# Expert sums of every block in four column quads with one join each, expert weights in two activations, gates from tanh, one root for two heads, and stages at other steps

**Trace summary.** How to read it: one execution, slowest core, us unless ns; L and a number is a source line. 1 busy time by engine, 2 the same in 40 slices (tenths; PEclk the granted TensorE clock), 3 DMA queues, 4 the chain that set the end, 5 groups by cost and what they waited for, 6 DMA issues and landing times.

```text
span 1146.0 us, 12350 instructions; the slowest of 8 cores (1123.2 to 1146.0 us)
## 1 busy us (share of the span) xinstructions
PE 742.6 (65%) x4226; PEld 292.9 (26%) x4226; DVE 650.0 (57%) x1545; ACT 521.6 (46%) x1297; POOL 287.4 (25%) x263
## 2 busy tenths in 40 slices
PE   4968964579665886578666563687688755753333
PEld 3856742123211221122111110122222212320000
DVE  3737124764968554865485221685554687468434
ACT  3745233565546642665265321344335445455223
POOL 0000001123332332243323121333233333224440
PEclk9988985799998899899978676999889977665555
DMA  7564400968888899789968899999988989799995
GB/s 203 166 212 152 180 18 19 311 238 282 288 266 289 268 321 335 254 268 318 351 239 274 313 309 329 338 336 337 336 305 285 337 291 326 266 333 319 327 344 217
DMA packets 45037, 312.24 MB, mean 272 GB/s; under 512 B 5416, under 2 KB 6312, under 8 KB 11440
## 3 DMA queue, kind: packets, MB, share of 16 engines
q0 software_dynamic: 36864, 268.45, 68.3%
q1 hardware_dynamic: 8112, 43.02, 11.8%
HBM read 311.19 MB, written 0.26 MB: 272 GB/s over the span
## 4 chain that ended last, share of the span: by engine, by line
PE 30%; DVE 24%; DMA 24%; ACT 17%; issue 4%; SPq 0%; POOL 0%; POOLq 0%; DVEq 0%; ACTq 0%
DMA ring<-in_pk_uv,ew_eidx 20%; PE accA L706 8%; DVE ring L1262 7%; PE accB L706 4%; DMA da_w<-in_da_w 4%; ACT L1036 2%; PE cb L626 2%; ACT ew_diag L1043 2%; ACT ew_hw L1038 2%; PE accB L651 2%; PE accA L701 2%; ACT ew_hg L1036 1%; PE cb L583 1%; ACT ew_xrep L1027 1%; DVE da_nmax L1297 1%
## 5 line engine op out<-in xcount | busy, mean ns | idle before, releaser
L513 POOL DMA_INDIRECT ring<-in_pk_uv,ew_eidx x256 | 286.6, 1119 | 836.9 <-PE accA L706 372.7
L1262 DVE SCALAR_TENSOR_TENSOR ring<-ring,ew_xrep 128x1024 f32<-128x1024 f32 x256 | 310.9, 1223 | 253.0 <-DMA ring<-in_pk_uv,ew_eidx 250.8
L706 PE MATMUL accA<-ring,ew_diag 128*32 128x512 f32 x512 | 278.5, 679 | 184.6 <-ACT ew_diag L1043 183.5
L1036 ACT ACTIVATE ew_hg<-ew_h 128x1 f32<-128x1 f32 x256 | 51.4, 201 | 369.9 <-DVE ring L1262 369.1
L706 PE MATMUL accB<-ring,ew_diag 128*32 128x512 f32 x256 | 132.1, 648 | 53.5 <-ACT ew_diag L1043 53.4
L706 PEld LDWEIGHTS accA<-ring,ew_diag 128*32 128x32 f32 x512 | 51.7, 118 | 365.9 <-ACT ew_diag L1043 236.6
L701 PE MATMUL accA<-ring,ew_diag 128*32 128x256 f32 x512 | 64.6, 587 | 104.9 <-ACT ew_diag L1043 103.7
L1043 ACT ACTIVATE ew_diag<-sel,ew_hw 128x32 f32<-128x32 f32 x256 | 82.2, 321 | 8.4
L1038 ACT ACTIVATE ew_hw<-ew_gates,ew_hg 128x1 f32<-128x1 f32 x256 | 75.4, 294 | 8.3
L1036 ACT ACT_TABLE_LOAD x47 | 60.3, 1283 | 5.9 <-DVE ring L1262 5.1
L706 PEld LDWEIGHTS accB<-ring,ew_diag 128*32 128x32 f32 x256 | 25.2, 114 | 141.4 <-ACT ew_diag L1043 89.2
(11 more groups left out here) (225 smaller groups left out, 1087.9 us busy)
## 6 DMA issues: line engine op xcount, KB each, us to landing
da_w<-in_da_w SPq DMA_DIRECT2D x24, 512.0 KB, 4.0
ew_sw_w<-in_sw_w SPq DMA_DIRECT2D x1, 5120.0 KB, 24.6
da_wo<-in_da_w_o SPq DMA_DIRECT2D x1, 4096.0 KB, 19.0
ring<-in_pk_uv,ew_eidx POOLq DMA_INDIRECT x256
ew_wo<-in_sw_w_o SPq DMA_DIRECT2D x1, 4096.0 KB, 23.6
ew_wq<-in_pk_wq SPq DMA_DIRECT2D x1, 4096.0 KB
ew_wq<-in_pk_wq SPq DMA_DIRECT2D x1, 3072.0 KB, 11.5
da_x_stage<-in_x_t SPq DMA_DIRECT2D x4, 512.0 KB, 9.1
```

What stands on the lines that cost most here:

```text
L513: pool.indirect_dma_start(out=ring[s % RING], out_offset=None, in_=a[f"pk_uv{int(m >= BLOCKS0)}"], in_offset=bass.IndirectOffsetOnAxis(ap= ...
L706: last = pe.matmul(acc[part, half], diag[:, s % 4], ring[s % RING][:, D + half * 512:D + (half + 1) * 512], start=(k == 0), stop=(k == STE ...
L1036: act.activation(hg[:, m % 2, at], h[:, m % 2, at], ACT.Gelu).then_inc(gelu_done, 1)
L1262: dve.scalar_tensor_tensor(out=u, in0=u, scalar=1.0, in1=xrep[:, b], op0=ALU.mult, op1=ALU.mult, accum_out=h[:, b, k:k + 1]).then_inc(dot_ ...
```

**Timings so far.**

- three runs: 1150.87, 1155.28, 1164.65 us
- median: 1155.28 us
- the profiled execution: 1147.89 us
- its span on the slowest core (core 1): 1146.0 us
- spans of the eight cores: 1123.2 to 1146.0 us
- PE, DVE, ACT, POOL busy: 742.6, 650.0, 521.6, 287.4 us
- ACT table loads ahead of `ew_hg`: 47, 60.3 us
- read from HBM: 311.19 MB, 272 GB/s over the span

**Computes.**

```python
def one_block(xb):
    q = (xb @ w_query).reshape(Tb, PK_HEADS, 2, PK_KEY_DIM // 2)
    sc = jnp.einsum('thcd,hcnd->thcn', q, sub_keys)
    s1, i1 = lax.top_k(sc[:, :, 0], K)
    s2, i2 = lax.top_k(sc[:, :, 1], K)
    cand = (s1[..., :, None] + s2[..., None, :]).reshape(Tb, PK_HEADS, K * K)
    cidx = (i1[..., :, None] * PK_N_KEYS + i2[..., None, :]).reshape(Tb, PK_HEADS, K * K)
    top_s, pos = lax.top_k(cand, K)
    eidx = jnp.take_along_axis(cidx, pos, axis=-1)
    g = jax.nn.softmax(top_s, axis=-1)
    hval = jax.nn.gelu(jnp.einsum('thkd,td->thk', u_emb[eidx], xb), approximate=False)
    w = (g * hval).astype(xb.dtype)
    return jnp.einsum('thk,thkd->td', w, v_emb[eidx])
```

**Patch.** Six things change.

1. `sum_experts` uses the quads for all blocks, in bank m % 2 of `accA`. Each block has a `join_sums` on ACT and an `add_sums` on DVE; for blocks 0 to 3 these come at steps 1 and 2 of the next block (`sum_plan`), for blocks 4 and 5 at step 0 of `own_block_plan`, ahead of `root` and `moments`. `accB` is no longer summed into.
2. `weigh` is a Gelu of `sel * h` into a 128x32 tile and a Copy of that scaled by the gate.
3. `route_exp` is a tanh of half the argument. DVE forms exp from it, (1 + t)/(1 - t), in part 5, and sums in the same instruction.
4. `head_moment`, `head_root` and `head_norm` run once for both units of a block.
5. The stages of a unit stand further apart, with other steps in `UNITS_AT`, and `turn_out`, `copy_out` and `mix` move to `first_norm_plan`.
6. Routing of block 1 starts at step 25 of block 0, its second half at block 1; routing of blocks 2 and 3 starts at steps 14 and 6. Some stages of the own blocks move by one step.

```diff
             def sum_experts(m, k):
-                _, acc, part = block_rows(m)
                 s = m * STEPS + k
                 if k == 0 and m == 0:
                     pe.wait_ge(v_out, 2 * NT)
-                if k == 0 and m == A_BLOCKS:
-                    pe.wait_ge(rq0_out, BLOCKS0)
-                if k == 0 and m == BLOCKS0:
-                    pe.wait_ge(sum_done, 1)
+                if k == 0 and m >= 2:
+                    pe.wait_ge(joined, m - 1)
                 pe.wait_ge(diag_ready, s + 1)
...
-                for half in range(2):
-                    last = pe.matmul(acc[part, half], diag[:, s % 4],
-                                     ring[s % RING][:, D + half * 512:D + (half + 1) * 512],
-                                     start=(k == 0), stop=(k == STEPS - 1))
-                last.then_inc(pv_done, 1)
+                for quad, cols in zip(QUAD, QCOLS):
+                    pe.matmul(accA[quad, m % 2, 0:D // QUARTERS], diag[:, s % 4],
+                              ring[s % RING][:, D:][:, cols], start=(k == 0), stop=(k == STEPS - 1)
+                              ).then_inc(pv_done, 1)
...
+                act.wait_ge(dot_done, s + 1)
+                if s >= 4:
+                    act.wait_ge(pv_done, sums_done(s - 3))
+                act.activation(spread[:, s % 4], sel[:], ACT.Gelu, scale=h[:, m % 2, at]).then_inc(gelu_done, 1)
                 if k % K == 0:
                     act.wait_ge(gates_ready, HH * m + k // K + 1)
-                act.wait_ge(dot_done, s + 1)
-                act.activation(hg[:, m % 2, at], h[:, m % 2, at], ACT.Gelu).then_inc(gelu_done, 1)
                 act.wait_ge(gelu_done, s + 1)
-                act.activation(hw[:, m % 2, at], gates[:, m % 2].rearrange("p a b -> p (a b)")[:, at], ACT.Copy,
-                               scale=hg[:, m % 2, at]).then_inc(gated, 1)
-                act.wait_ge(gated, s + 1)
-                if s >= 4:
-                    act.wait_ge(pv_done, sums_done(s - 3))
-                act.activation(diag[:, s % 4], sel[:], ACT.Copy, scale=hw[:, m % 2, at]).then_inc(diag_ready, 1)
+                act.activation(diag[:, s % 4], spread[:, s % 4], ACT.Copy,
+                               scale=gates[:, m % 2].rearrange("p a b -> p (a b)")[:, at]).then_inc(diag_ready, 1)
...
-                act.activation(shifted[:, hh], shifted[:, hh], ACT.Exp).then_inc(exp_out, 1)
+                act.activation(shifted[:, hh], shifted[:, hh], ACT.Tanh, scale=0.5).then_inc(exp_out, 1)
...
-                    own.link(dve.tensor_reduce(gsum[:, hh:hh + 1], shifted[:, hh], AX.X, ALU.add))
+                    own.link(dve.tensor_scalar(eij[:, 0], shifted[:, hh], -1.0, 1.0, ALU.mult, ALU.add))
+                    own.link(dve.reciprocal(eij[:, 1], eij[:, 0]))
+                    own.link(dve.scalar_tensor_tensor(out=shifted[:, hh], in0=shifted[:, hh], scalar=1.0,
+                                                      in1=eij[:, 1], op0=ALU.add, op1=ALU.mult,
+                                                      accum_out=gsum[:, hh:hh + 1]))
...
-        UNITS_AT = {2: 2, 3: 34, 4: 66, 5: 98}
+        UNITS_AT = {2: (10, 16), 3: (34, 40), 4: (60, 66), 5: (82, 88)}
...
+            return {"pe": {}, "act": {k: [("join_sums", m)]}, "dve": {k + 1: [("add_sums", m)]}}[engine]
...
-                    "act": {0: [("root", n)], 1: [("copy_turned", n)], 3: [("keys_twice", j + 1)],
-                            4: [("keys_raw", j + 1)], 5: [("copy_queries", j)],
+                    "act": {0: [("join_sums", A_BLOCKS + j), ("root", n)], 2: [("copy_turned", n)],
+                            4: [("keys_twice", j + 1)], 5: [("keys_raw", j + 1)], 6: [("copy_queries", j)],
...
-                parts.append(route_plan(engine, 1, [{0: 22, 1: 23, 2: 24, 3: 24, 4: 25, 5: 26},
-                                                    {0: 27, 1: 28, 2: 28, 3: 29, 4: 30, 5: 31}], 20))
+                parts.append(route_plan(engine, 1, [{0: 27, 1: 28, 2: 29, 3: 29, 4: 30, 5: 31}], 25))
```

263 lines of the change are left out of this document (120 added, 143 removed).

**Outcome.** The edit saved 3.9% of the run time.

| | before | after |
|---|---|---|
| median of the runs | 1156.42 us (4 runs) | 1112.26 us (4 runs, 1110.87 to 1113.79) |
| ratio, 95% interval | | 0.9613, 0.9552 to 0.9673 |
| span of the profiled execution | 1146.0 us | 1111.7 us |
| PE, DVE, ACT, POOL busy | 742.6, 650.0, 521.6, 287.4 us | 552.5, 658.1, 433.7, 298.4 us |
| granted clock of the eight cores | 0.81 to 0.83 | 0.64 to 0.65 |

What follows compares the result with a forecast made beforehand. Expert-row DMA bandwidth bounds the gather phase, except 88 us in which the DMA engines run dry. Terms of 22 + 8 + 14 - 12 = 32 us off the 1155.3 us median gave 1123 us, range 1086 to 1158.

Steps and rivals of the forecast that it cites:

- units respaced: Blocks 0 to 3: scores stand two steps ahead of the maxima; gain 22 us, bounds 0 and 29.
- index hold: End of block 0: gather 32 held about 8 us by block 1's later index row; cost 4 us.
- quads: Five more blocks summed in quads, 11 us; with the weights about half of 14 taken, 8 us together.
- two-operation weights: Each gather's weight chain 0.2 us shorter, up to 3 us, inside the joint 8 us with quads.
- table loads and shared roots: ACT table loads from 99 to 60; gain 14 us, 9 in block 0 and 5 elsewhere, bounds 3 and 25.
- the slack: How late a dot product may be before the DMA engines stand: 3.1 us with halves, 4.2 with quads.
- Front: Ahead of the output projection: the root waits for the second head, with its table load; cost 2 us.
- Bandwidth-bound: Blocks 0 to 3: slack enough for every step, all 68.7 us lost there go; 1088 us; chance 0.18.
- Low clock: PE at its lower clock costs 20 us in five blocks, leaving a gain of 8; 1147 us; chance 0.18.
- Crowded steps slower: Blocks 0 to 3: DVE is the bound in two crowds each, costing 56 us; 1173 us; chance 0.07.
- Nothing: Memory shared by eight cores is the limit, other cores fill one's stalls; 1153 us; chance 0.05.
- The signs: Blocks 0 to 3 at 300 to 325 GB/s; wrong if block 4's rate falls or crowded dots stay over 7 us apart.

Runs made afterwards that it cites:

- e10: The kernel before with the new spacing alone, plus joins and shared roots; halves stay in blocks 0 to 5; ratio to the kernel before 0.9955.
- e5: The changed kernel with the old stage spacing and block 1's whole routing back in block 0; ratio to the kernel before 0.9715.
- e9: The kernel before with quads for all sums, plus joins and shared roots; ratio to the kernel before 0.9866.
- e4: The changed kernel with every block summed in halves, blocks 6 and 7 too; ratio to the kernel before 0.9912.
- e8: The kernel before with only two-operation weights and tanh gates; ratio to the kernel before 0.9826.
- e2: The changed kernel with three-operation weights again, the wait for the gates ahead of the Gelu; ratio to the kernel before 0.9691.
- e3: The changed kernel with Exp gates and DVE's plain sum instead of tanh, 28 more table loads; ratio to the kernel before 0.9622.
- e6: The changed kernel with block 1's first 16 gathers using block 0's first index row, so none waits for an index; ratio to the kernel before 0.9549.
- e7: The changed kernel with block 1's chain at its old steps and its whole routing at steps 22 to 31 of block 0; ratio to the kernel before 0.9566.
- e12: The changed kernel with two extra matmuls behind each gather's sum from a block's fifth on, to keep PE's clock up; ratio to the kernel before 0.9748.

**Why the prediction was right, and which of its terms were not.**

The forecast was 32 us less, at 1123; measured were 44 us less, at 1112. The direction, the range and the mechanism in the large (slots that come back late, with the DMA engines dry) held. The terms did not add up the way I had them, and their errors partly cancelled; that the total came within 12 us is in part luck:

| term | predicted | alone, on before | taken out last |
|---|---|---|---|
| units respaced, with the index hold | 22 - 4 = 18 | 5 (e10) | 12 (e5) |
| quads | 5 to 6 of the 8 | 15 (e9) | 35 (e4), some 25 without blocks 6 and 7 |
| two-operation weights | 2 to 3 of the 8 | 20 with tanh (e8) | 10 (e2) |
| table loads and shared roots | 14 | | 2 for 28 loads, less DVE's work for tanh (e3) |

e9 and e10 carry the joins and the shared roots too, so neither is quite one part. The three kernels with one part each (e8, e9, e10) gain 20, 15 and 5 us, 40 of the 44.

**The step that failed is the slack.** I turned dot to issue of single gathers (4.83 us with halves, 3.66 with quads) into a slack of 3.1 and 4.2 us, so quads were worth 1.2 us wherever the slack was used up. For a gather in steady flow that is right; the figure is 3.45 now. But over blocks 0 to 2 of the kernel before (cores 0 to 3) the mean is 6.2 us, which leaves 15.7 - 7.8 - 6.2 = 1.7 us and not 3.1. For block 2 (means over its 32 gathers and sums over them, medians of cores 0 to 3; "wait for PE" is from the end of a gather's weight to the start of its sum, in all, and the last column the part of it in which PE works on another gather's sum):

| kernel | steps | sums | dot to issue | wait for PE | behind sums |
|---|---|---|---|---|---|
| before | old | halves | 5.8 | 19.6 | 9.8 |
| weights and tanh (e8) | old | halves | 5.1 | 13.6 | 5.3 |
| quads (e9) | old | quads | 4.5 | 11.6 | 0.5 |
| old spacing (e5) | old | quads | 3.9 | 7.4 | 0.2 |
| spacing (e10) | new | halves | 7.8 | 38.3 | 21.2 |
| halves (e4) | new | halves | 7.6 | 40.1 | 22.1 |
| three-operation weights (e2) | new | quads | 6.0 | 21.0 | 1.9 |
| after, two executions | new | quads | 5.2, 5.4 | 18.5, 21.9 | 1.6, 2.4 |

At the old steps quads shorten dot to issue by 1.2 to 1.3 us, as I had it, but are worth 13 to 15 us of time and not 5 to 6. At the new steps they shorten it by 1.8 (e10 against e2) to 2.5 (e4 against after), and are worth some 25: the new steps put more of PE's other work in front of the sums, and in halves the sums then stand behind one another. So quads were mis-sized two and a half to five times. My sentence that the slack of blocks 0 to 3 "is used on stalls that the respacing already removed", by which I halved the term, has it the wrong way round: the two parts help each other. Spacing with halves brings 5 us (e10), or next to nothing beside two-operation weights and tanh (e4, blocks 6 and 7 aside, against e8), and with quads 12. A comparison that I left out says the same: in a burst dot products come 1.15 us apart, and the sum in halves, 1.81 us at the full clock, is longer. I had both durations at the lower clock in the rows, 3.62 and 1.08, and used them only as latencies. How much of the time lies in bursts, and how much behind PE's other stages, was not separated.

**Two-operation weights: too small.** I forecast 0.2 us per gather, and for a gather of block 7 it is 0.21. In block 2 the mean is 0.6 to 0.8 us longer with three operations (e2, 6.0), and the time 10 us. (0.2 us is also a sixth of the 1.17 that quads save there, not a quarter.) Latency is not yet time: with Exp gates (e3) it is 5.8, for 1.7 us.

**Units respaced: right in kind, too large.** The scores' waits fell from 22.0 to 10.5 us and POOL's 9 us hole is gone (beside the index hold its longest wait in blocks 0 to 2 is 5.74 us on this core), but DVE still stands 2.53 us at block 2's first maxima, because "two steps ahead" is not 6.3 us where gathers come close together. The other crowded steps are not all inside the slack either: the dot products of 457.63 and 464.64 are 7.01 us apart, of which DVE waits 3.31 for the keys' scores (`ew_sc`, L1001). The 5 and 12 us of e10 and e5 are net of the index hold; if it costs the 7 us of e6 in both, the spacing itself is 12 to 19 us against 22.

**Index hold: too small.** I forecast that gather 32 would be held some 8 us, for a cost of 4. POOL's wait was 15.23 us; the sum of gather 27, from which I counted, ended at 300.56, so 11.3 us of it are the hold, and removing it gave 7, all in block 0. I left out that DVE, crowded in steps 27 to 31, is itself 3 to 4 us a step (dot products at 297.48, 301.10, 305.17, 309.00, 311.81), which is 2 of the 3 us too little.

**Table loads: the count right, the place wrong.** 60 loads in all, as forecast; 9 us put in block 0 came from the spacing (e10: 12 us there) and not from the loads (e8: nothing there). About half of e8's gain in the table lies in blocks 5 and 6, which were to stay within 3 us of now and are 5.9 and 5.4 shorter in the changed kernel. The share of the shared roots was not tried by itself.

The Trainium skill (ScalarE: Activation LUTs, What ACT_TABLE_LOAD costs) adds a drain of 1.38 us to each switch; by that e3's 28 loads would be 74 us of ACT, as an estimate. The trace does not agree: e3's groups show 36 us more, at 1283 ns a load and with 0.7 and 0.3 us idle ahead of them.

**Costs.** Front: the projection now runs at a lower clock and the root's load stands ahead of it:

```profile
157.45 1.28 ACT L954 ACT_TABLE_LOAD   x1
158.74 0.20 ACT L954 ACTIVATE da_rms<-da_ss 128x2 f32<-128x2 f32 x1
```

```profile
161.53 6.31 PE L631 MATMUL cb<-da_wo,da_oT 128*32 128x256 f32 x64 [0.57 <-ACT da_oT L962]
```

6.31 us against 5.10, at a clock of 0.57 against 0.71. The first gather is issued at 197.08, 1.1 us later than the earlier trace rows; the median of the cores' first dot products is 1.3 and 2.6 us later in the two executions (2 predicted). Block 1's crowd was foreseen in kind and is the smallest gain of all, 3.0 us; in e7, without the routing in its first steps, it is 4 us shorter.

**The rivals.** Bandwidth-bound: blocks 2 and 3 go near it, at DMA shares of 0.96 and 0.97, blocks 0 and 1 not (0.89, 0.92). Low clock: the clock fell as it said (0.65 against 0.81 to 0.83), and its result, 1147, did not come. What the low clock costs is not measured: the projection of the front is 1.2 us longer, and e12, at the old clock, is slower, but with 279 us of matmuls more. The rule of the Trainium skill (TensorE: Matmul & The Clock Gate, What's actually happening), that activity lifts the clock, agrees with e12, whose idle-filling matmuls took 0.65 to 0.82. Crowded steps slower: the crowd is real at block 1, but DVE idles 20 to 37% of blocks 0 to 2 and not under 10%, and a gain of 44 us is left. Nothing: excluded.

**The signs.** The granted clock (0.55 to 0.68 in blocks 0 to 4), the 60 table loads and the first gather came as forecast. Block 0 stayed under 300 GB/s (292), and blocks 5 and 6 moved by more than 3 us. Of the two signs of being wrong one came in part: in blocks 0 to 2 of the profiled execution each core has one to three pairs of dot products over 7 us apart, up to 8.33, against five to eight before, up to 11.56. Block 4's rate, 331 against 337 GB/s, is as good as unchanged.

**What to carry to other kernels.**

A slack worked out from one gather in steady flow says too little where stages stand in the same queue: take the latency as it is on average in the crowded stretches, and compare each engine's time per item with the rate at which the pipeline catches up. Distances counted in steps of a list shrink where items come close together, just where they are needed. And where parts share one slack, price a part both alone and taken out last: the quads here were 15 us the one way and some 25 the other, the spacing 5 and 12, and a sum of terms can come near while none of them is right.

**What the runs showed of the hardware.**

- Sums with a 32-column stationary operand: at a granted clock of 1.00, one gather's 1024 columns take 1.81 us as two halves into one quadrant of 32 partitions, and 0.64 us as four quarters into the four quadrants. At the lower clock 3.62 and 1.08. So four quadrants run largely beside each other.
